# A two-block transformer on one core: latent attention on the minimum of negated logits, and weight splits placed elsewhere in the opening and the norms

## What was changed

Latent attention forms `-scale * logits + mask` bounded from above and takes its minimum, as the other attentions already do; the exponential uses this with scale -1, and the separate negation goes. In the opening the split of the third unit goes between the angle operations. In ln1, ln2, ln4 and ln5 the split that stood between centring and scaling is done half by VectorE, half by GpSimd (`shared_lo`). After a feed-forward the other split goes in quarters between the evictions of the last unit. The modulation matmuls go ahead of the mean sums, into bank 5, and their columns ahead of the centring. Three of the eight squares for rms1 go from GpSimd to VectorE.

Cut here to its core: the removed names, the constructor's calls and `X_SQUARES = {"pool": (0, 1, 3, 5, 7), "dve": (2, 4, 6)}` are left out.

```diff
@@ -400,6 +399,8 @@
         pool_hi = sem("pool_hi")
         pool_split = sem("pool_split")
         half_in = sem("half_in")
+        w_part = sem("w_part")
+        x_squared = {"pool": sem("x_squared_pool"), "dve": sem("x_squared_dve")}
         w_upper = sem("w_upper")
         half_mean = sem("half_mean")
         half_centred = sem("half_centred")
@@ -450,6 +451,10 @@
         EVEN0 = {"mla_o": 1, "fox_o": 1 + HEADS // 2}
 
         W_HALF = [slice(0, UW // 2), slice(UW // 2, UW)]
+
+        SHARED = {"ln1": UNIT0["xa_o0"] + 5, "ln2": UNIT0["ffn_down0"] + 12,
+                  "ln4": UNIT0["xa_o1"] + 5, "ln5": UNIT0["ffn_down1"] + 12}
+        SHARED_N = {n: k + 1 for k, n in enumerate(SHARED)}
 
         def half_square(c, h):
             return SQ2[c // 4][:, c % 4, HALF[h]]
@@ -857,8 +862,30 @@
                             mm.then_inc(m_turned, 1)
                 return behind
 
-            def half_norm(name, rows_ready):
+            def mod_sums(f):
+                pe.wait_ge(mod_step, MOD_S * MOD_N * (f + 1))
+                pe.wait_ge(y_free, DC * f + 6)
+                for b in range(4):
+                    mm = nc.tensor.matmul(bank[5][32 * b:32 * b + 32, S // 2:S // 2 + MOD_N], FOLD, MODP[:, :, b],
+                                          start=True, stop=True)
+                mm.then_inc(mod_mm, 1)
+
+            def x_squares(h):
+
+                to = bank[5 + 2 * h][:, HALF[h]]
+                for c in range(DC):
+                    for by, cs in X_SQUARES.items():
+                        if c in cs:
+                            pe.wait_ge(x_squared[by], len(cs) * h + cs.index(c) + 1)
+                    mm = nc.tensor.matmul(to, ONES, half_square(c, h), start=(c == 0), stop=(c == DC - 1))
+                mm.then_inc(half_var, 1)
+
+            def half_norm(name, rows_ready, f=None):
+                if f is not None:
+                    mod_sums(f)
                 half_means(name, rows_ready)
+                if f is not None:
+                    pe.wait_ge(mod_out, f + 1)
                 for h in range(2):
                     half_squares(name, h)
 
@@ -1121,13 +1148,7 @@
                 wide_stage(f"ffn_in{f}", xpairs(), fill, halves=True)
                 down_stage(f)
                 if norm[0] == "l":
-                    half_norm(norm, (y_free, DC * f + DC))
-                    pe.wait_ge(mod_step, MOD_S * MOD_N * (f + 1))
-                    pe.wait_ge(half_centred, 8 * CENTRED[norm, 0] + 8)
-                    for b in range(4):
-                        mm = nc.tensor.matmul(bank[4][32 * b:32 * b + 32, 0:MOD_N], FOLD, MODP[:, :, b],
-                                              start=True, stop=True)
-                    mm.then_inc(mod_mm, 1)
+                    half_norm(norm, (y_free, DC * f + DC), f)
 
             cross_attention(0, "mla_o")
             feed_forward(0, "ln1", "ln2")
@@ -1256,8 +1277,8 @@
             feed_forward(1, "ln4", "ln5")
 
 
-            half_squares("rms1", 0)
-            wide_stage("fox_u", xpairs(), "rms1", halves=True, amid=lambda: half_squares("rms1", 1))
+            x_squares(0)
+            wide_stage("fox_u", xpairs(), "rms1", halves=True, amid=lambda: x_squares(1))
             wait_unit("fox_f", 0)
             slot = UNIT0["fox_f"] % 2
@@ -1414,20 +1435,16 @@
                     copy(dst, bank[t % 4][:, :]).then_inc(tile_free, 1)
                 after_unit("mla_uq", i, i, TILE0["mla_uq"] + 3 * i + 3)
 
-            def attention(name, groups, heads, scale, out_tile, after=None):
+            def attention(name, groups, heads, out_tile, after=None):
                 steps = 4 * heads
                 s0 = STEP0[name]
                 xa = name[:2] == "xa"
 
                 def exps(g, i):
                     w = MEM if xa else P * (i % 4) + P
-                    if scale is None:
-                        act.wait_ge(max_done, g * steps + (s0 + i + 1))
-                    else:
-                        act.wait_ge(negmax_done, g * steps + (s0 + i + 1))
-                    low, by = (MX, -1.0) if scale is None else (NM, scale)
+                    act.wait_ge(max_done, g * steps + (s0 + i + 1))
                     pb = PBUF[name][:, i % 4, 0:w]
-                    nc.scalar.activation(pb, pb, ACT.Exp, bias=low[:, i % 4:i % 4 + 1], scale=by,
+                    nc.scalar.activation(pb, pb, ACT.Exp, bias=MX[:, i % 4:i % 4 + 1], scale=-1.0,
                                          accum_out=RS[:, i % 4:i % 4 + 1]).then_inc(exp_done, 1)
 
                 def evac(g, i):
@@ -1906,6 +1923,8 @@
                 nc.vector.scalar_tensor_tensor(out=RT[:, k, :], in0=TRN[:, :], scalar=-c1, in1=ANG[:, :],
                                                op0=ALU.mult, op1=ALU.add).then_inc(turns_dve, 1)
                 dve.wait_ge(turns_dve, 6 * k + 4)
+                if k == 0:
+                    next_lo(dve, "mla_in", 0, 0)
                 nc.vector.scalar_tensor_tensor(out=RT[:, k, :], in0=TRN[:, :], scalar=-c2, in1=RT[:, k, :],
                                                op0=ALU.mult, op1=ALU.add).then_inc(turns_dve, 1)
                 dve.wait_ge(turns_dve, 6 * k + 5)
@@ -1938,7 +1957,7 @@
                 nc.vector.tensor_tensor(KR[:, :] if r == 0 else x, RP[:, 0, :], RP[:, 1, :], ALU.add).then_inc(rope_dve, 1)
                 dve.wait_ge(rope_dve, 3 * r + 3)
 
-            for i in range(3):
+            for i in range(1, 3):
                 next_lo(dve, "mla_in", i, i)
             normalise_rank(1, (4, 5), 0)
             rank_lows((4, 5), 2)
@@ -1966,17 +1985,9 @@
                     in1 = bias(g, i)
                     dve.wait_ge(logits_ready, g * steps + (s0 + (i // 2 * 2 + 2 if xa else i + 1)))
                     dve.sem_inc(logits_seen, 1)
-                    negated = name != "mla"
-                    nc.vector.tensor_tensor_reduce(pb, logits_bank(name, i)[:, 0:w], in1, -scale if negated else 1.0,
-                                                   -TAKEN if negated else TAKEN, ALU.add, ALU.min if negated else ALU.max,
+                    nc.vector.tensor_tensor_reduce(pb, logits_bank(name, i)[:, 0:w], in1, -scale,
+                                                   -TAKEN, ALU.add, ALU.min,
                                                    MX[:, i % 4:i % 4 + 1]).then_inc(max_done, 1)
-
-                def negate(g, i):
-                    if name != "mla":
-                        return
-                    dve.wait_ge(max_done, g * steps + (s0 + i + 1))
-                    nc.vector.tensor_scalar(NM[:, i % 4:i % 4 + 1], MX[:, i % 4:i % 4 + 1], -scale, None,
-                                            ALU.mult).then_inc(negmax_done, 1)
 
                 def invert(g, i):
                     dve.wait_ge(exp_done, g * steps + (s0 + i + 1))
@@ -1999,13 +2010,12 @@
                         out_tile(g, i // 4)
 
                 def tick(at):
-                    for op, step in ((before, at(0)), (invert, at(0)), (normalise, at(0)), (maxima, at(LAG)), (negate, at(LAG)),
+                    for op, step in ((before, at(0)), (invert, at(0)), (normalise, at(0)), (maxima, at(LAG)),
                                      (outs, at(-4 if xa else -5))):
                         if step is not None and op is not None:
                             op(*step)
                 for i in range(LAG):
                     maxima(0, i)
-                    negate(0, i)
                 pipeline(dve, groups, steps, 4 if xa else 5, LAG, tick)
 
             dve.wait_ge(x_kept, DC)
@@ -2079,13 +2089,20 @@
                 for c in range(DC):
                     nc.vector.tensor_tensor(ZB[:, c, :], src[:, c, :], RSTD[:, :], ALU.mult).then_inc(scaled, 1)
 
-            def half_centre(name, ready):
-                for h in range(2):
-                    dve.wait_ge(half_mean, CENTRED[name, h] + 1)
-                    for c in range(DC):
-                        dve.wait_ge(*ready(c))
-                        z = ZB[:, c, HALF[h]]
-                        nc.vector.tensor_tensor(z, z, bank[4 + 2 * h][:, HALF[h]], ALU.subtract).then_inc(half_centred, 1)
+            def half_centre(name, ready, h):
+                dve.wait_ge(half_mean, CENTRED[name, h] + 1)
+                for c in range(DC):
+                    dve.wait_ge(*ready(c))
+                    z = ZB[:, c, HALF[h]]
+                    nc.vector.tensor_tensor(z, z, bank[4 + 2 * h][:, HALF[h]], ALU.subtract).then_inc(half_centred, 1)
+
+            def shared_lo(name):
+
+                u, cols = SHARED[name], W_HALF[0]
+                dve.wait_ge(w_hi, u + 1)
+                dve.wait_ge(w_part, SHARED_N[name])
+                nc.vector.tensor_tensor(WL[:, u % 2, cols], RAW[:, u % 2, cols], f32(WH[:, u % 2, cols]),
+                                        ALU.subtract).then_inc(w_split, 1)
 
             def half_scale(name, h, src, c):
                 nc.vector.tensor_tensor(ZB[:, c, HALF[h]], src[:, c, HALF[h]], RSTD[:, HALF[h]],
```

(101 more changed lines are left out.)

## The program it belongs to

```python
def first_block(x, mem, ...):
    for i in range(2):
        y = mla_mixer(x, ...) if i == 0 else dsa_mixer(x, ...)   # latent / sparse attention
        x = layer_norm(ALPHA * x + y, ln_g[i, 0], ln_b[i, 0])                       # ln0, ln3
        y = memory_cross_attention(x, mem, ...)
        x = layer_norm(ALPHA * x + y, ln_g[i, 1], ln_b[i, 1])                       # ln1, ln4
        y = swiglu_ffn(x, ...)
        x = layer_norm(ALPHA * x + y, ln_g[i, 2], ln_b[i, 2])                       # ln2, ln5
    return x

def second_block(x, c, ...):
    sh1, sc1, g1, sh2, sc2, g2 = split(silu(c) @ mod_w + mod_b, 6)
    h = _rmsnorm(x, norm1_g) * (1 + sc1) + sh1                                      # rms1
    ... forgetting attention and pooling; x = x + g1 * (mixed @ w_out)
    h = _rmsnorm(x, norm2_g) * (1 + sc2) + sh2                                      # rms2
    x = x + g2 * _conv_ffn(h, ...)
    return _rmsnorm(x, final_g)
```

## The kernel as it stood

| | before |
|---|---|
| median of 3 executions | 2373.37 us |
| lowest, highest | 2326.97, 2376.90 us |
| the profiled execution's own time | 2327.43 us |
| its span in the trace | 2325.6 us |
| PE busy | 2246.8 us, 97% of the span |
| DVE busy | 1268.3 us, 55% |
| ACT busy | 935.9 us, 40% |
| POOL busy | 292.2 us, 13% |
| granted TensorE clock, mean | 0.991 of full speed |
| PE in the chain that ended last | 89% |

### Its profile

How to read it: one execution, slowest core, us unless ns; L and a number is a source line. 1 busy time by engine, 2 the same in 40 slices (tenths; PEclk the granted TensorE clock), 3 DMA queues, 4 the chain that set the end, 5 groups by cost and what they waited for, 6 DMA issues and landing times.

```text
span 2325.6 us, 47515 instructions
## 1 busy us (share of the span) xinstructions
PE 2246.8 (97%) x18846; PEld 2149.6 (92%) x18846; DVE 1268.3 (55%) x2578; ACT 935.9 (40%) x1547; POOL 292.2 (13%) x320
## 2 busy tenths in 40 slices
PE   7999999999999999999999999999989998999998
PEld 6978999999999987877999999999979898999998
DVE  5578444565562267788444565553155655666513
ACT  4567354332322143577354332222144554344312
POOL 3000200100000051355210100000033002000001
PEclk9999999999999999999999999999999999999999
DMA  5333241345543221100241345553212203233321
GB/s 157 74 98 93 87 164 59 88 122 155 139 142 111 91 67 53 56 2 19 91 163 57 89 118 136 144 146 107 90 46 91 79 19 88 80 104 90 109 90 55
DMA packets 303947, 219.07 MB, mean 94 GB/s; under 512 B 34442, under 2 KB 290384, under 8 KB 303824
## 3 DMA queue, kind: packets, MB, share of 16 engines
q1 hardware_dynamic: 251856, 188.79, 27.2%
q10 hardware_dynamic: 50208, 25.69, 4.2%
q0 software_dynamic: 1760, 2.88, 0.4%
HBM read 207.58 MB, written 2.10 MB: 90 GB/s over the span
## 4 chain that ended last, share of the span: by engine, by line
PE 89%; DVE 4%; ACT 3%; issue 1%; POOL 1%; DMA 0%; DVEq 0%; SPq 0%; ACTq 0%; POOLq 0%
PE bank L707 69%; PE bank L824 5%; PE bank L911 4%; PE bank L881 2%; PE bank L1236 2%; PE bank L1187 1%; PE bank L1010 1%; PE bank L1079 1%; POOL ZS L2507 1%; PE bank L1071 1%; PE bank L1170 1%; DVE ZB L2088 1%; PE bank L1288 1%; ACT BI L1332 1%; DVE WL L674 1%
## 5 line engine op out<-in xcount | busy, mean ns | idle before, releaser
L707 PE MATMUL bank<-XH,WH 128*128 128x256 f32 (+1 forms) x3184 | 888.9, 279 | 11.4 <-DVE WL L674 5.3
L707 PE MATMUL bank<-XL,WH 128*128 128x256 f32 (+1 forms) x3184 | 887.0, 279 | 0.0
L707 PE MATMUL bank<-XH,WL 128*128 128x256 f32 (+1 forms) x3184 | 887.0, 279 | 0.0
L674 DVE TENSOR_TENSOR WL<-RAW,WH 128x2048 fp32r<-128x2048 f32 x166 | 383.1, 2308 | 531.8 <-ACT WH L670 531.8
L707 PEld LDWEIGHTS bank<-XH,WH 128*128 128x128 f32 (+1 forms) x3184 | 599.9, 188 | 12.6 <-DVE WL L674 5.4
L707 PEld LDWEIGHTS bank<-XH,WL 128*128 128x128 f32 (+1 forms) x3184 | 603.6, 190 | 0.0
L707 PEld LDWEIGHTS bank<-XL,WH 128*128 128x128 f32 (+1 forms) x3184 | 600.3, 189 | 0.2 <-issue 0.2
L670 ACT ACTIVATE WH<-RAW 128x2048 fp32r<-128x2048 f32 x171 | 327.4, 1915 | 590.1 <-PE bank L707 552.0
L707 PE MATMUL bank<-HH,WH 128*128 (+1 forms) x1056 | 295.0, 279 | 0.9 <-DVE HF L2207 0.9
L707 PE MATMUL bank<-HH,WL 128*128 (+1 forms) x1056 | 294.9, 279 | 0.0
L707 PE MATMUL bank<-HL,WH 128*128 (+1 forms) x1056 | 294.9, 279 | 0.0
(11 more groups left out here) (353 smaller groups left out, 3649.9 us busy)
## 6 DMA issues: line engine op xcount, KB each, us to landing
RAW<-in_ffn_w_in SPq DMA_DIRECT2D x88, 512.0 KB, 4.7
MB<-in_mod_w ACTq DMA_DIRECT2D x48, 512.0 KB, 4.9
RAW<-in_ffn_w_down SPq DMA_DIRECT2D x44, 512.0 KB, 4.1
RAW<-in_ffn_up SPq DMA_DIRECT2D x44, 512.0 KB, 4.6
RAW<-in_xa_w_kv SPq DMA_DIRECT2D x32, 512.0 KB, 4.4
RAW<-in_ffn_down SPq DMA_DIRECT2D x22, 512.0 KB, 4.1
RAW<-in_xa_w_q SPq DMA_DIRECT2D x16, 512.0 KB, 4.1
RAW<-in_xa_w_o SPq DMA_DIRECT2D x16, 512.0 KB, 3.9
```

Of the source, the lines that this page charges most:

```text
L674: nc.vector.tensor_tensor(WL[:, par, :], RAW[:, par, :], f32(WH[:, par, :]), ALU.subtract).then_inc(w_split, 1)
L707: mm = nc.tensor.matmul(out_ap[:, cols], l, moving, start=(start and n == 0 and k == 0), stop=(stop and n == len(parts) - 1 and k == len(o ...
```

## Forecast, written ahead of the run

TensorE, busy 97% of the span, was taken to bound the kernel. Gains of 5 + 1 + 4.4 + 3 + 3 + 2 = 18 us, less 4 us, gave 14 us (0.6%): 2,314 us, from 2,302 to 2,362.

## On the chip

Change in run time: +1.1%.

| | before | with the change |
|---|---|---|
| median, lowest to highest (10 executions each) | 2327.40 us, 2310.60 to 2376.90 | 2354.01 us, 2345.33 to 2393.17 |
| ratio to the kernel before, 95% interval | | 1.0112 (1.0069 to 1.0155) |
| the profiled execution's own time / span | 2327.43 / 2325.6 us | 2392.70 / 2390.9 us |
| PE busy | 2246.8 us | 2326.8 us |
| DVE busy | 1268.3 us | 1263.6 us |

The kernel became 1.1% slower.

A forecast was written before the change was run, and what follows sets the result against it.

The forecast's parts named there:

- The sign: Whole kernel: 14 us (0.6%) faster; chances 0.18 faster by over 2%, 0.80 within 2%, 0.02 slower by over 2%.
- The step that failed: Whole kernel: TensorE, busy 97% of the span, bounds it; changes elsewhere can only shorten the few places where it stands still.
- The rival named: Four norms: GpSimd's split halves come late, engines slow one another, some 5 us each, about 2,335 us; no separate chance.
- The terms of the sum: Whole kernel: 5 + 1 + 4.4 + 3 + 3 + 2 = 18 us gained, less 4 us for GpSimd work and modulation columns.
- Opening, forecast 5 us: Third weight unit's split comes twelve operations earlier, inside the angle series; nearly all of TensorE's 5.3 us wait goes.
- Latent attention, forecast 1 us: 64 negations leave VectorE; ScalarE waited 16.6 us for them, TensorE only 2.1 us at the start; 1 us gained.
- ln1 and ln4, forecast 1.1 us each: Norms: half of the 2.20 us split between centring and scaling goes to GpSimd, gaining about 1.1 us each.
- ln2, forecast 2.6 us: Norm after a feed-forward: about 1.1 us from halving its split, 1.5 us from moving another split between evictions.
- ln5 and rms1, forecast 7.6 us: Last norm and next: 1.1 us halved split, 1.5 us moved split, 3 us earlier modulation sums, 2 us shared squares.

## Afterwards

### Why the prediction was wrong

**The sign.** The forecast was 14 us faster (2,314 us); measured was 1.1% slower, median 2354.01 against 2327.40 us. The main cause is the address of the activations that the dense matmuls read: with the 32-byte buffer of negated maxima gone, all of them lay 32 bytes nearer to the weights, and the dense matmuls, which started 113.3 or 117.8 ns apart, then started 117.3 or 118.7 ns apart. On some 15,100 matmuls the mean went from 115.38 to 118.09 ns, 41 us, and in the stretches shown the granted clock was at its full level and TensorE did not wait. Less the some 17 us gained (below) that leaves 24 us, and 1.1% of 2327.40 us is 26 us. With the change and those 32 bytes kept unused the kernel took 2294.58 us, 1.1% faster than before (ratio 0.9888, 0.9844 to 0.9933); the kernel before with nothing but 32 bytes put in took 2370.75 us (ratio 1.0215).

**The step that failed** is the first one: that a change elsewhere "can only shorten the few places where TensorE stands still". The sum took the spacing of 97% of the span as given and priced only the waits. The removed buffer was read as the end of an operation, not as a move of addresses: what the runs showed in its place is that the spacing itself rose by 2.71 ns on average, 41 us in all. That the spacing is no constant stood in the profile before: 356 matmuls in one stretch of 40 us (480 to 520 us) and 342 in another (1400 to 1440 us), both busy throughout at the full clock.

**The rival named**, that GpSimd's half of the splits would come late and cost 5 us in each norm, did not happen: every norm of the table below became shorter. Its figure, about 2,335 us, came nearer the measured time by chance alone.

**The terms of the sum** were nearly right together: they add up to 18.4 us, stated as 18, and 14 us after the deduction; some 17 us were found with the bytes kept. From the starts of the matmuls, in us, from the last dense matmul ahead of a norm to the first one behind it:

| | before | change | change, 32 bytes kept |
|---|---|---|---|
| ln1 | 11.16 | 10.34 | 10.33 |
| ln2 | 12.80 | 11.05 | 11.33 |
| ln4 | 11.16 | 10.34 | 10.34 |
| ln5 and rms1 | 26.47 | 21.30 | 21.70 |
| the two halves of the products behind rms1 | 28.04 | 30.17 | 29.71 |

- Opening, forecast 5 us: about 8.5 us. The third unit's products began at 40.58 us before; the 193rd dense matmul, 48 behind that beginning, starts at 48.79 us before and at 39.66 us with the bytes kept, and 0.6 us of these 9.1 us are closer spacing. The wait of 5.3 us had a second price. TensorE stood still from 35.3 to 40.6 us, and from 39.2 to 46.1 us the granted clock was at its lower level, 1.2 GHz: the first 25 matmuls behind the wait started some 213 ns apart, and the 48 took about 2.5 us longer than at the spacing of 117.8 ns. With the change, with or without the bytes kept, the clock does not fall there. The stretch from 40 to 80 us had a mean granted clock of 0.92 before and 1.00 after. The Trainium skill, page "TensorE: Matmul & The Clock Gate", section "Part 1: The HAM clock gate", says that the default state is throttled and activity releases the throttle. The trace agrees as far as this stretch goes.
- Latent attention, forecast 1 us: about 2 us. Its first matmul started 6.9 us earlier with the change and the first dense matmul behind it 8.7 us earlier; with the bytes kept it is 9.3 and 11.4 us. Part of that may be the clock, which was at its lower level for 6.8 us there before (from 138.2 us) and for 3.4 us with the change, with or without the bytes kept; the parts were not separated. ScalarE's 16.6 us of waiting was worth 2 us at most.
- ln1 and ln4, forecast 1.1 us each by moving half the split: 0.8 us each.
- ln2, forecast 2.6 us: 1.5 us with the bytes kept.
- ln5 and rms1, forecast 7.6 us: 4.8 us up to the first product, of which 1.7 us go again in the products behind it, 3.1 us in all. TensorE's wait for the squares fell from 5.9 to 1.9 us, more than the 2 us forecast for it. The 1.7 us lie in the first 72 products, which took 9.24 us before and 10.91 us with the bytes kept: there the granted clock was at its lower level (mean 0.51 from 1698 to 1704 us), and before it was at its full level from the first of them on. Why the lower level fell on the products in the later kernel is not shown.

**The size beyond that.** The profiled execution with the bytes kept is 37.2 us shorter than that before (2288.4 against 2325.6 us). Some 17 us are the terms above; 15,244 x (115.38 - 114.03) ns = 21 us come from more stretches at 113.3 ns and fewer at 117.8. Both spacings occur at one and the same distance between stationary and moving operand. What chooses between them in a stretch was not tried and stays open, so how much of the 1.1% that the kernel gained with the bytes kept is earned by the change itself is known only from the terms above.

### What to carry to other kernels

Where tiles are laid out one behind another, a buffer that is added or removed moves everything allocated behind it. Where dense matmuls fill the span, compare their start-to-start spacing before and after before reading any wait, and keep the distance between stationary and moving operands fixed (by an unused place, or by allocating small tiles behind the large ones) when another part of a kernel is judged.

A wait can cost TensorE more than its length, where the clock is at its lower level behind it: here taking out a wait of 5.3 us gained about 8 us, some 2.5 us of it from the clock.

### What the runs showed of the hardware that was not expected

Matmuls of 128x128 by 256 columns, each with its own weight load, at the full granted clock. Distance is that from the stationary to the moving operand in each partition, against the kernel before (57,024 bytes from the start of `WH` to that of `XH`):

| distance | spacing of starts, ns |
|---|---|
| as before, also with both 64 bytes higher | 113.3 or 117.8 |
| 32 bytes less | 117.3 or 118.7 |
| 32 bytes more | 118.3 |
| 64 bytes less | 118.7 |
| 64 bytes more | 120.0 |

From best to worst that is 5.9%. The Trainium skill, page "TensorE: Matmul & The Clock Gate", section "Step-by-step: what each phase is for", says that TensorE has two independent read ports on SBUF and that loading the next weights doesn't steal bandwidth from the running matmul. The start-to-start time measured here does not fit that: it depends on where the two operands lie to one another, 113.3 ns at one distance and 120.0 ns at 64 bytes more, whether or not other engines and the DMA are at work. By what mechanism, and with what period in bytes, these runs do not show. Nor do they show what chooses between the two spacings at one distance.
